# A hybrid attention layer on 8 cores: selected-branch units placed between sliding-branch units, the second forgetting pair in weight slots, projections spread by another rule, mask rows copied by DMA

**Profiler page.** One profiled execution on the slowest core, in us unless ns is written; L12 is line 12 of the kernel. 1 busy time (PEld: TensorE's weight loads), 2 busy tenths in 40 slices (PEclk: granted clock), 3 DMA queues, 4 the chain that ended last, 5 costly groups with the idle time before them and its releaser, 6 DMA issues.

```text
span 1201.7 us, 25510 instructions; the slowest of 8 cores (1195.7 to 1201.9 us)
## 1 busy us (share of the span) xinstructions
PE 1148.5 (96%) x8991; PEld 629.0 (52%) x8991; DVE 619.9 (52%) x1306; ACT 631.7 (53%) x1264; POOL 67.6 (6%) x127
## 2 busy tenths in 40 slices
PE   3988988999999999999999999999999999999997
PEld 2555566676676666754444445444444444444443
DVE  2546667642434434333344366447565565747467
ACT  5655789999998999962222266430212112020354
POOL 0000223111110000000000000000000000000000
PEclk9989999999999999999999999999999999999999
DMA  9953040002020020442041040422211121111034
GB/s 217 235 102 61 7 70 19 3 2 40 3 39 5 4 37 20 107 140 79 11 71 36 1 89 1 88 40 49 53 36 35 35 36 36 36 35 36 1 117 164
DMA packets 18362, 65.91 MB, mean 55 GB/s; under 512 B 4320, under 2 KB 4704, under 8 KB 14016
## 3 DMA queue, kind: packets, MB, share of 16 engines
q0 software_dynamic: 4752, 34.61, 16.2%
q1 hardware_dynamic: 13488, 29.69, 8.0%
HBM read 90.30 MB, written 8.39 MB: 82 GB/s over the span
## 4 chain that ended last, share of the span: by engine, by line
PE 88%; DMA 4%; DVE 4%; issue 3%; ACT 1%; DVEq 0%; POOL 0%; ACTq 0%; SPq 0%
PE bank L327 88%; DMA RG<-x 4%; DVE RG L327 3%; ACT RG L327 1%; DVEq L167 0%; DVEq L160 0%; DVE uT L327 0%; POOL RG L327 0%; ACTq L167 0%; SPq L167 0%
## 5 line engine op out<-in xcount | busy, mean ns | idle before, releaser
L327 ACT ACTIVATE RG<-bank 128x512 bf16<-128x512 f32 (+3 forms) x888 | 460.6, 622 | 349.4 <-PE bank L327 344.8
L327 PE MATMUL bank<-uT,arena 128*128 128x512 bf16 x2048 | 491.0, 379 | 2.4 <-DMA arena<-wall 2.3
L327 PE MATMUL bank<-RG 128*128 128x65 bf16 (+8 forms) x3860 | 350.1, 228 | 16.7 <-DVE RG L327 13.5
L327 PEld LDWEIGHTS bank<-uT,arena 128*128 128x128 bf16 x2048 | 199.6, 98 | 215.5 <-issue 3.1
L327 DVE TENSOR_TENSOR RG<-RG,bank 128x512 f32<-128x512 f32 x320 | 218.8, 686 | 144.3 <-PE bank L327 140.9
L327 PE MATMUL bank<-arena,RG 128*128 128x512 bf16 x1280 | 279.5, 379 | 0.0
L327 PEld LDWEIGHTS bank<-RG 128*128 128x128 bf16 (+3 forms) x3860 | 205.1, 98 | 105.8 <-issue 23.9
L327 PEld LDWEIGHTS bank<-arena,RG 128*128 128x128 bf16 x1280 | 124.6, 98 | 148.3
L327 DVE TENSOR_TENSOR RG<-RG 128x512 bf16<-128x512 f32 (+3 forms) x203 | 120.4, 593 | 155.4 <-ACT RG L327 150.8
L327 ACT ACTIVATE RG<-RG 128x512 f32<-128x512 f32 (+3 forms) x149 | 86.5, 585 | 73.4 <-DVE RG L327 46.7
L327 DVE CAST RG<-bank 128x128 bf16<-128x128 f32 (+3 forms) x132 | 60.0, 457 | 89.3 <-PE bank L327 88.0
(11 more groups left out here) (34 smaller groups left out, 235.2 us busy)
## 6 DMA issues: line engine op xcount, KB each, us to landing
arena<-wall POOLq DMA_DIRECT2D x32, 1024.0 KB, 10.0
RG<-x SPq DMA_DIRECT2D x32, 512.0 KB, 13.6
out<-RG SPq DMA_DIRECT2D x32, 256.0 KB, 2.1
RG<-c_qx SPq DMA_DIRECT2D x8, 144.0 KB
RG<-wall POOLq DMA_DIRECT2D x1, 1024.0 KB, 13.5
RG<-RG SPq DMA_DIRECT2D x48, 4.0 KB, 1.8
RG<-c_kx SPq DMA_DIRECT2D x4, 144.0 KB
RG<-c_kx SPq DMA_DIRECT2D x8, 64.0 KB, 1.8
```

The costliest lines, as they stand in the source:

```text
L327: return P.emit(eng, lambda e, method=method, kw=kw: getattr(e, method)(**kw), ins, outs, inc)
```

**Timings so far.**

| | before |
|---|---|
| time, median of 3 runs | 1206.81 us (1202.4 to 1234.3) |
| profiled execution, its own time | 1204.45 us |
| its span on the slowest core | 1201.7 us (all cores 1195.7 to 1201.9) |
| TensorE (PE) busy | 1148.5 us, 96% |
| VectorE (DVE) busy | 619.9 us, 52% |
| ScalarE (ACT) busy | 631.7 us, 53% |
| GpSimd (POOL) busy | 67.6 us, 6% |
| DMA, mean over the span | 55 GB/s |

**Reference program.**

```python
# NSA: 8 heads of 64 in 2 groups; q, k, v are projections of u = rms_norm(x)
s_c = q @ kcmp * scale - slopes * dist_c            # compressed: 127 blocks
p_cmp = masked_softmax(s_c, dist_c >= 0);  o_cmp = p_cmp @ vcmp
imp = einsum('bghtn,nj->bgtj', p_cmp, overlap)      # block importance, per group
_, sel_idx = lax.top_k(score(imp), 16)              # 16 of 32 blocks of 64 keys
o_sel = masked_softmax(q @ ks[sel] ...) @ vs[sel]   # selected: needs imp of all 4 heads of the group
o_win = masked_softmax(q @ kw, window of 512) @ vw  # sliding
o_n = gates[0]*o_cmp + gates[1]*o_sel + gates[2]*o_win
# FoX: 8 heads of 64, causal, logit[t,s] += sum_{s<j<=t} log f_j
o_f = masked_softmax(q_f @ k_f * scale + cq - csum, causal) @ v_f
mg = sigmoid(u @ w_merge_gate + b)
y = g_a * (o_n @ w_branch_nsa) + g_b * (o_f @ w_branch_fox)
h = x + y @ w_out
h = h + square(relu(rms_norm(h) @ w_up)) @ w_down
return rms_norm(h)
```

**Patch.** The order of the tiles is new: selected units for the first 1024 queries (which need no top-k, as at most 16 blocks exist there) and later those of group 0 for the other queries stand between the compressed and sliding units. FoX pair 1 gets two positions X2 and X3 of the weight stream as its query and key buffers; no block is loaded there. Pairs 2 and 3 take the query buffers of groups 0 and 1. The filler rate may go up to 1.5 times the slack instead of 1.0, and the fillers have new starts and deadlines. Of the four copies of the mask rows, three go by DMA. The output transposes of chunks 0 to 6 all move into the last pair's stage. The first weight block is asked for after the first tile of x instead of after the second, the third after the fifth instead of the sixth.

```diff
-STREAM = ['TM', 'KV', 'QN', 'W1V', 'FOX0', 'FOX1', 'FOX2', 'FOX3']
+STREAM = ['TM', 'KV', 'QN', 'W1V', 'FOX0', 'FOX1', 'X2', 'X3', 'FOX2', 'FOX3']
...
             if i0 == 0:
+                W.pump(n=1)
                 P.dma('sp', prm[:, :], prm_d)
...
         W.pump(n=2, after=[x_tok[1]])
-        W.pump(n=3, after=[x_tok[5]])
+        W.pump(n=3, after=[x_tok[4]])
...
         def fill_bank():
-            if now[0] < stage[2]:
+            if now[0] < cmp_end + 4:
                 return 7
...
-                    if not force and t < stage[2] and t < state['end'] + COOL:
+                    if not force and t < cmp_end + 4 and t < state['end'] + COOL:
...
-                want = max(d['act'] - d['pe'], 0.0) * min(1.0, left / max(room[t], 0.1))
+                want = max(d['act'] - d['pe'], 0.0) * min(1.5, left / max(room[t], 0.1))
...
             for hl in range(1, 4):
-                E('dve', 'tensor_copy', out=QN[g][hl][64:96, tsl], in_=QN[g][0][64:96, tsl])
-
-        FQ = [fq, qnA[0:2], qnB[0:2], fq]
-        FK = [fk, qnA[2:4], qnB[2:4], fk]
-        FV = [fv0, fv1, vsaug, vwaug]
+                P.dma('sp', QN[g][hl][64:96, tsl], QN[g][0][64:96, tsl])
+
+        px = [W.slot_ap(STREAM.index(nm)).rearrange('p (a t) -> p a t', a=2) for nm in ('X2', 'X3')]
+        FQ = [fq, [px[0][:, a, :] for a in range(2)], qnA[0:2], qnB[0:2]]
+        FK = [fk, [px[1][:, a, :] for a in range(2)], qnA[2:4], qnB[2:4]]
+        FV = [fv0, fv1, vwaug, vsaug]
...
+        for tg in range(4):
+            cw(0, 0, tg)
+        for hl in range(1, 4):
+            cw(0, hl, 0)
+            sel(0, hl - 1, 1)
+            cw(0, hl, 1)
+            cw(0, hl, 2)
+            sel(0, hl - 1, 0)
+            cw(0, hl, 3)
+        cw(1, 0, 0)
+        sel(0, 3, 1)
+        cw(1, 0, 1)
+        cw(1, 0, 2)
+        sel(0, 3, 0)
+        cw(1, 0, 3)
+        late0 = [(hl, tg) for hl in range(4) for tg in (2, 3)]
+        for hl in range(1, 4):
+            cw(1, hl, 0)
+            sel(1, hl - 1, 1)
+            cw(1, hl, 1)
+            sel(0, *late0.pop(0))
+            cw(1, hl, 2)
+            sel(1, hl - 1, 0)
+            cw(1, hl, 3)
+            sel(0, *late0.pop(0))
+        for u in late0:
+            sel(0, *u)
+        sel(1, 3, 0)
+        sel(1, 3, 1)
+        for hl in range(4):
+            for tg in (2, 3):
+                sel(1, hl, tg)
+        stage = [0] * 4
+        cmp_end = mark['cwend', 1]
...
-        fox_fill(0, stage[2] - 12, stage[4] - 8)
-        fox_fill(1, stage[3] + 4, stage[5] - 8)
-        ot_fill(0, 4, stage[4] + 4)
-        fox_fill(2, stage[4] + 4, stage[6] - 8)
-        fox_fill(3, stage[5] + 4, stage[7] - 8)
-        ot_fill(4, 2, stage[6] + 4)
-        ot_fill(6, 1, stage[7] + 4)
+        fox_fill(0, mark['cwend', 0], stage[4] - 8)
+        fox_fill(1, mark['cwend', 0], stage[5] - 8)
+        fox_fill(2, mark['selend', 0] + 4, stage[6] - 8)
+        fox_fill(3, stage[4] + 4, stage[7] - 8)
+        tiles[stage[6] - 1]['post'].append(lambda: [W.release(STREAM.index(nm)) for nm in ('X2', 'X3')])
+        ot_fill(0, 7, stage[7] + 4)
```

More of the change, by code:

```diff
@@ L381, in pump @@
                     pos = self.loaded
-                    P.dma('pool', self.slot_ap(pos), wall_d[BLK[STREAM[pos]]], after=after)
+                    if STREAM[pos] in BLK:
+                        P.dma('pool', self.slot_ap(pos), wall_d[BLK[STREAM[pos]]], after=after)
                     self.loaded += 1
@@ L956, in two, with three @@
                 E('dve', 'tensor_tensor', out=r1, in0=cneg, in1=a123[0], op=ALU.subtract)
+            def three():
                 E('dve', 'tensor_copy', out=a123[1], in_=r1)
@@ L959, in two @@
                 E('dve', 'tensor_copy', out=a123[2], in_=r1)
[L960 to L980, removed]
+            return one, two, three
+        mark = {}
+        def zero_rows(g, hl):
+            P.dma('sp', QN[g][hl][64:96, 0:1024], cd['c_kx'][1, 0:32, 0:1024])
@@ new lines, in cw @@
+        def cw(g, hl, tg):
+            nonlocal tiles
+            mark.setdefault(('cw', g), len(tiles))
+            h = g * 4 + hl
+            nv = 65 if tg < 2 else 97
+            ct = unit_tiles([([(0, 0, 512)], [])], lambda i: kcmpaug[g][tg][0:100, :], QN[g][hl], 100, tg, lambda i: vcmpaug[g][:, 0:nv], nv,
+                            nsa_post(0, h, g, hl, tg), 2)
+            wt = unit_tiles(window_tiles(tg), lambda i: kwaug[g][0:100, i * 128:(i + 1) * 128], QN[g][hl], 100, tg, lambda i: vwaug[:, i, g, :], 65,
+                            nsa_post(2, h, g, hl, tg), next_o())
+            tiles += wt[:1] + ct + wt[1:]
+            if tg == 1:
+                tiles[-1]['post'].append(lambda: zero_rows(g, hl))
+            mark['cwend', g] = len(tiles)
@@ new lines, in sel @@
+        def sel(g, hl, tg):
+            nonlocal tiles
+            mark.setdefault(('sel', g, tg), len(tiles))
+            tiles += unit_tiles(causal_tiles(tg), lambda i: ksaug[g][0:100, i * 128:(i + 1) * 128], QN[g][hl], 100, tg, lambda i: vsaug[:, i, g, :], 65,
+                                nsa_post(1, g * 4 + hl, g, hl, tg), next_o())
+            mark['selend', g] = len(tiles)
+        for tg in range(4):
[7 more added lines that the diff above has]
+            cw(0, hl, 3)
@@ L991, in build_program @@
         stage.append(len(tiles))
-        F = Fill(0, stage[1] - 6)
-        one, two = forget_sums()
+        F = Fill(0, mark['cw', 1] - 6)
+        one, two, three = forget_sums()
         F.group(plain(one, 0.2))
@@ L1001, in build_program @@
                                 lambda b, c=c, tsl=tsl: halves(b, qnB[2 * c:2 * c + 2], tsl, 0.125, ('dve', 'dve')), MM))
-                if c == 0 and tg == 0:
-                    F.group(plain(two, 0.1))
+                if c == 0 and tg < 2:
+                    F.group(plain((two, three)[tg], 0.1))
         F.group(plain(lambda: W.release(pos_qn)))
         fillers.append(F)
-        def zero_rows(g):
-            for hl in range(4):
-                P.dma('sp', QN[g][hl][64:96, 0:1024], cd['c_kx'][1, 0:32, 0:1024])
         for g in range(2):
-            base = (stage[1], stage[2])[g]
+            base = mark['cwend', g]
             tiles[base - 1]['post'].append(lambda g=g: topk_prep(g))
-            tiles[base + 3]['post'].append(lambda g=g: zero_rows(g))
+            step = (3, 4)[g]
             for i in range(8):
-                tiles[base + 4 + 6 * i]['post'].append(lambda g=g, i=i: topk_tile(g, i))
-            F = Fill(base + 54, (stage[2], stage[3])[g] - 5)
-            for tg in (2, 3):
+                tiles[base + 1 + step * i]['post'].append(lambda g=g, i=i: topk_tile(g, i))
+            for j, tg in enumerate((2, 3)):
+                F = Fill(base + 1 + step * (4 * j + 3) + LAG + 5, mark['sel', g, tg] - 9)
                 F.group(plain(lambda g=g, tg=tg: sel_rows(g, tg), 0.25))
-            fillers.append(F)
-        fox_fill(0, stage[2] - 12, stage[4] - 8)
-        fox_fill(1, stage[3] + 4, stage[5] - 8)
-        ot_fill(0, 4, stage[4] + 4)
-        fox_fill(2, stage[4] + 4, stage[6] - 8)
-        fox_fill(3, stage[5] + 4, stage[7] - 8)
-        ot_fill(4, 2, stage[6] + 4)
-        ot_fill(6, 1, stage[7] + 4)
+                fillers.append(F)
+        fox_fill(0, mark['cwend', 0], stage[4] - 8)
[4 more added lines that the diff above has]
+        ot_fill(0, 7, stage[7] + 4)
         for tg in range(3):
```

**Predicted.** TensorE was taken to bound the kernel nearly everywhere behind the front, ScalarE close behind. Gains of 6, 2 and about 1 us, with the front 0 to 2 either way, sum to about 9 off some 1205: 1196 us, range 1187 to 1207.

**Outcome.** Run time went down by 0.69%.

The changed kernel takes 1196.24 us in the median (1194.67 to 1196.97), against 1205.93 us for the kernel before: a ratio of 0.9931 with a 95% interval of 0.9915 to 0.9947, which stands for some 8 us. Times here are medians of all runs and ratios compare only the fast ones, as in some executions the cores of a die show a lower clock and take longer. Its profiled execution took 1195.82 us; its slowest core is core 0.

A forecast was written before the change was run, and what follows sets the result against it.

The forecast's parts named there:

- first step: Whole kernel: no product is removed, so only TensorE's idle time or loose matmuls in the attention can be won; under 24 us.
- term of 8 us for the compressed and sliding units: Compressed and sliding units, above all group 1's: 6 us of TensorE idle time won, 2 us more from looser matmuls.
- term of 1 us for the selected and FoX units: Selected and FoX stages: already full of TensorE work, so they give only about 1 us.
- term of 0 to 2 us either way for the front: Front: DMA is busy at 0.94, so the earlier weight block only reorders bytes; 0 to 2 us either way.
- rival that was named, at 1215 us: Before FoX pairs projections pile up; last pair's transposes bind TensorE and VectorE; gain lost plus some 10 us; no chance given.

**Why the prediction came out right, and where its reasons did not.**

The forecast was 1196 us with 1187 to 1207 us as its range; 1196.24 us was measured. The total was right, and so was its first step: no product is taken away, so only time can be won in which TensorE stands idle or its matmuls run loosely, which kept the gain under 2%. That the total came so close is luck: of the sum's 9 us, 8 were put in the wrong part of the attention, and the errors cancelled. In one trace of each kernel the NSA part lost 4.2 us, the FoX part won nearly 9 and the start 2.7. Here the attention is the time from the first to the last matmul with the triangular mask, its NSA part runs up to the first score of a FoX pair, and its FoX part is the rest; all are means of the eight cores of one execution of each kernel.

**The term of 8 us for the compressed and sliding units was in the wrong place.** The NSA part, which holds them and the selected units that now stand between them, took 259.2 us in place of 255.0: it lost 4.2 us. The prediction saw 6.2 us in which TensorE stood idle from 166 to 206 us and took them, with 2 us more, as won once projections ran there. The changed kernel has projections there, and its exponentials in that stretch, though of other units, fell from 36.8 to 32.0 us of busy time on core 0. The cleanest test is the kernel before with pair 0's projection allowed beside those units and nothing else: TensorE was busy 67.3 us of 74 with it and 67.8 without it, and the attention took 6.1 us longer. The hole was not one that this filler could fill. TensorE's waits there are on VectorE (5.6 us without the projection, 7.5 with it), which closes units, empties projection banks and does the top-k steps in one queue; which of these is the limit was not separated.

**The term of 1 us for the selected and FoX units was too small; the main gain of the attention lies there.** The FoX part fell from 161.4 to 152.6 us, nearly 9 us, which outweighs what the NSA part lost. The prediction judged these units by the stretch from 250 to 350 us, which was full, and took the rest as alike. But full then is not full later: the kernel before ran out of projections at about 340 us, as the next pair, pair 2, had to wait for group 1's query buffers, and had two projections left to do beside the FoX pairs, whose exponentials they held up. With two weight slots as buffers for pair 1, which leaves group 0's query buffers to pair 2, and with the later pairs moved up, one core ran 225 wide projection matmuls by 360 us in place of 192, and 153 exponentials from 360 to 440 us in place of 135. Taking the slots and the starts that they allow away again, with everything else left as changed, gave 192 and 143, a FoX part of 157.8 us, and cost 2.9 us of the 4.7 us that the attention gained (416.5 to 411.8 us). Putting the tiles back in the old order cost only 1.0 us in the sum, 7.0 us lost in the NSA part and 6.0 us won in the FoX part. Parts taken out one at a time need not add up, and what is left, some 0.8 us, was not split among the rest of the edit (filler rate, pair 0's start, mask rows by DMA, place of the transposes): whether one of these wins more and another loses is open.

**The term of 0 to 2 us either way for the front was a gain.** The prediction held that an earlier block only reorders bytes. It does, and TensorE's first transpose now waits 13.5 us for the identity matrix; yet the attention started at 103.1 instead of 105.8 us. The metric is the slowest core, and behind the attention every core takes 676.6 to 677.1 us in every trace, so a late start counts in full. The front's edit alone in the kernel before took 1201.14 us against 1202.95 us, a ratio of 0.9985 (0.9972 to 0.9999): some 1.8 us, and between 0.1 and 3.4. Taking it out of the changed kernel gave 1199.66 us in place of 1196.24, in another set of runs. Over all traces the cores start at 102.9 us in the mean with the new front and at 104.6 us with the old. Why was not tried; the traces show one trade: on the slowest core of the kernel before, TensorE waits 6.8 us for weight blocks in the front (first line), and on that of the changed kernel it has no such wait and the one for the identity matrix (second line).

```profile
PE bank L327 <- DMA arena<-wall: 6.8, 2, 4.7
```

```profile
PE bank L327 <- DMA identb<-c_ident: 13.5, 1, 13.5
```

**Part of what was won was given back.** In the changed kernel the top-k steps of group 0 stand three tiles apart, where they stood six apart before, and at 186 us TensorE waits 3.4 us for VectorE; the granted clock falls behind it. Spreading the steps to six tiles again removed that wait and shortened the attention by 1.2 us, with no change in the ratio (0.9932, against 0.9931). And the transposes that clogged the start of the FoX pairs clog the last pair instead: a burst of the same form stands at 477 us rather than 367 us. What that costs was not measured.

**The rival that was named, at 1215 us, did not come,** though its parts are in the trace: the burst of transposes stands at the last pair.

The main cause of the measured 0.7% is thus twofold: buffers that let pairs 1 and 2 be projected earlier, so that less TensorE work is left beside the FoX pairs (2.9 us of attention, mean of the cores), and a front whose slowest core starts the attention earlier (some 1.8 us). The mixing of the units, the largest part of the edit, carries 1.0 us of the attention, with the rules that hang on it.

**What to carry to other kernels.**

Idle time of the limiting engine says that time may be won, not that any work put there wins it: ask first which engine ends the wait, and whether the filler also loads that engine. Look for filler that runs out: list when each piece of off-path work becomes ready and when it is used up, and free a buffer, even an idle weight slot, for the piece that comes late. Read all stretches before calling a stage full. And look for the gain where work leaves, as well as where it goes: here the part that took in the projections grew longer, and the part that was rid of them grew shorter by more.

**What the runs showed of the hardware.**

The granted clock fell on some cores and not on others that run the same program and were as busy. In the run with spread top-k steps TensorE was busy all 10 us from 180 to 190 us on core 4 and on core 7, with a clock of 1.00 on both; from 190 to 200 us it was busy 8.08 us on core 4 with a clock of 0.83, and 8.09 us on core 7 with 1.00. The three cores whose mean clock was 0.997 took 408.9 us for the attention in the mean, the five at 0.994 to 0.996 took 411.7 us: such a fall goes with some 2.8 us in this run. TensorE's waits for other engines from 178 to 205 us were the same on core 4 and core 7: 2.7 us in three waits, the longest 1.4 us. The Trainium skill's page "TensorE: Matmul & The Clock Gate" (section "What's actually happening") has it that the clock is at one of two levels, 1.2 or 2.4 GHz; the 0.83 of a 10 us stretch agrees as a mix of both.

A large load put ahead of a small one held it up here. With the first weight block asked for at 1.6 us, the 32 KB identity matrix, asked for at 2.0 us on another queue, released TensorE only after a wait of 13.5 us. In the kernel before, with the identity asked for at the same 2.0 us and the first weight block at 10.1 us (core 0), TensorE's first transpose ran at 8.1 us; with the front's edit alone it waited 14.6 us for the identity.

The Trainium skill's page "DMA: Bandwidth & Descriptors" (section "Queues, rings and completion order") says that each DMA engine takes turns between the queues it has work for, packet by packet; the trace agrees with it so far as both queues moved bytes in the first 20 us.
